# Weight loads of two attentions woven between modulation rows, with an earlier bias flip and token split

### What is the reference?

```python
def moba_attention(x, w_in, w_out, rel_bias):      # one block of 256 tokens, 8 heads of 128
    q, k, v = heads(x @ w_in)
    s = q @ k.T * Dh ** -0.5 + rel_t[:, t5_bucket(qpos - kpos)]
    return merge(softmax(where(qpos >= kpos, s, -inf)) @ v) @ w_out

def stick_breaking_attention(q, k, v): ...         # the attention of the first of the two layers
...
mod = silu(c) @ w_mod[L] + b_mod[L]                # 6 vectors of 1024; rows of w_mod summed ahead
```

### What was edited?

In `attention_loads` the second set of modulation rows is issued ahead of the waits for the first projection and the token split, and so ahead of the values of pair 1. The three parts of pair 2 are issued one by one between the loads of the third set. At p = 0 the first two parts of the output weights go between the loads of the fourth set, and pair 3 between those of the fifth. On TensorE, `flip_bias` is called ahead of `scores` and `turn_v` in the first step. On ScalarE, `tokens_high(0)` is called ahead of the wait for the written bias and its load.

```diff
@@ attention_loads(p)
                 pair_weights(p, 1, (1,))
+                mod_rows(p, 1)
                 sp.wait_ge(qkv_done, NG * p + 1)
                 sp.wait_ge(xlo_ready, p + 1)
                 pair_weights(p, 1, (2,))
                 part_used(p, 1)
-                pair_weights(p, 2)
-                mod_rows(p, 1)
-                mod_rows(p, 2)
+                mod_rows(p, 2, [lambda c=c: pair_weights(p, 2, (c,)) for c in range(3)])
+                mod_rows(p, 3, [] if p else [lambda n=n: out_weights(p, n) for n in range(2)])
                 part_used(p, 3)
-                pair_weights(p, 3)
-                mod_rows(p, 3)
-                mod_rows(p, 4, [] if p else [lambda n=n: out_weights(p, n) for n in range(2)])
+                mod_rows(p, 4, [lambda c=c: pair_weights(p, 3, (c,)) for c in range(3)])
                 mod_rows(p, 5, [] if p else [lambda n=n: out_weights(p, n) for n in range(2, 4)])
@@ step(p, g, half, s, first) on TensorE
                 if p == 0 and first:
                     turn_vectors()
+                    flip_bias()
                 scores(p, g, first)
                 turn_v(p, g, s)
-                if p == 0 and first:
-                    flip_bias()
@@ ScalarE
             columns(0)
+            tokens_high(0)
             act.wait_ge(bias_written, 16)
             act.dma_start(bias_tiles, ...).then_inc(bias_loaded, 16)
-            tokens_high(0)
```

### What did one profiled run look like?

One profiled execution on the slowest core, in us unless ns is written; L12 is line 12 of the kernel. 1 busy time (PEld: TensorE's weight loads), 2 busy tenths in 40 slices (PEclk: granted clock), 3 DMA queues, 4 the chain that ended last, 5 costly groups with the idle time before them and its releaser, 6 DMA issues.

```text
span 1799.8 us, 24597 instructions
## 1 busy us (share of the span) xinstructions
PE 1726.3 (96%) x9364; PEld 1038.7 (58%) x9364; DVE 852.0 (47%) x1444; ACT 506.5 (28%) x735; POOL 22.1 (1%) x68
## 2 busy tenths in 40 slices
PE   7999999999999999999999997999999989999997
PEld 6965333333333333333333335876999978769997
DVE  4854331322313223131313135764999668656675
ACT  4521111111111111111111115764343355443442
POOL 1000000000000000000000001000000000000000
PEclk9998999999999999999999998999999989999999
DMA  9898999999999999999999998763898368636652
GB/s 329 300 346 344 402 427 429 428 428 429 429 428 429 427 429 429 428 429 428 429 429 429 427 397 284 248 199 127 283 281 255 109 181 289 204 93 190 193 176 70
DMA packets 199554, 585.51 MB, mean 325 GB/s; under 512 B 10828, under 2 KB 151444, under 8 KB 174516
## 3 DMA queue, kind: packets, MB, share of 16 engines
q1 hardware_dynamic: 196416, 583.58, 84.3%
q10 hardware_dynamic: 3092, 1.30, 0.3%
HBM read 583.78 MB, written 1.08 MB: 325 GB/s over the span
## 4 chain that ended last, share of the span: by engine, by line
issue 98%; POOL 1%; POOLq 0%; DVE 0%; DVEq 0%
POOL stats L643 1%; POOLq L642 0%; DVE x_rows L1781 0%; POOLq L615 0%; DVE ps L1779 0%; DVEq L1780 0%; POOL mask_causal L616 0%; POOL mask_strict L616 0%; POOL identb L616 0%; POOL uinc L616 0%; POOL ustrict L616 0%; POOL ltri L616 0%; POOL flip L616 0%; POOLq L637 0%; POOL scratch L638 0%
## 5 line engine op out<-in xcount | busy, mean ns | idle before, releaser
L1903 DVE TENSOR_TENSOR scratch<-ps,scratch 128x512 f32<-128x512 f32 x32 | 22.2, 692 | 645.2 <-PE ps L1122 645.2
L1110 PE MATMUL ps<-big,scratch 128*64 128x512 f32 x1360 | 300.4, 594 | 13.6 <-DMA big<-in_moe_w_gate_up 12.8
L950 PE MATMUL ps<-x_split,w_split 128*128 128x256 f32 x1344 | 243.7, 283 | 0.1
L1110 PEld LDWEIGHTS ps<-big,scratch 128*64 128x64 f32 x1360 | 95.6, 137 | 213.5 <-issue 181.7
L950 PEld LDWEIGHTS ps<-x_split,w_split 128*128 128x128 f32 x1344 | 212.3, 192 | 3.6 <-DVE w_split L1549 0.5
L953 PE MATMUL ps<-x_split,w_split 128*128 128x256 f32 x672 | 190.4, 283 | 0.0
L1110 PE MATMUL ps<-weights_and_columns,scratch 128*64 128x512 f32 x688 | 152.3, 594 | 6.2 <-DMA weights_and_columns<-in_moe_w_gate_up 6.2
L722 PE MATMUL ps<-x_split,w_split 128*128 128x256 f32 x528 | 155.0, 294 | 3.2 <-DVE w_split L1554 2.6
L1139 PE MATMUL ps<-big,scratch 128*64 128x512 f32 x704 | 155.9, 595 | 0.0
L1438 ACT ACTIVATE scratch<-ps 128x1024 f32<-128x1024 f32 x32 | 32.8, 1024 | 436.5 <-PE ps L1110 436.5
L724 PE MATMUL ps<-x_split,w_split 128*128 128x256 f32 x528 | 149.4, 283 | 0.0
(11 more groups left out here) (340 smaller groups left out, 2164.8 us busy)
## 6 DMA issues: line engine op xcount, KB each, us to landing
big<-in_moe_w_gate_up SPq DMA_DIRECT2D x85, 2048.0 KB, 33.2
big<-in_moe_w_down SPq DMA_DIRECT2D x44, 2048.0 KB, 33.7
weights_and_columns<-in_moe_w_gate_up SPq DMA_DIRECT2D x41, 2048.0 KB, 31.9
weights_and_columns<-in_moe_w_down SPq DMA_DIRECT2D x20, 2048.0 KB, 36.2
scratch<-in_w_mod SPq DMA_DIRECT2D x56, 512.0 KB, 5.5
weights_and_columns<-in_w_ffn_gate SPq DMA_DIRECT2D x44, 512.0 KB, 4.1
weights_and_columns<-in_w_ffn_up SPq DMA_DIRECT2D x44, 512.0 KB, 5.4
weights_and_columns<-in_w_ffn_down SPq DMA_DIRECT2D x44, 512.0 KB, 5.5
```

The lines of the kernel that those rows point to most:

```text
L950: mm(bank(4 + 2 * s + c, T), hi[:, c, k, :].bitcast(F32R), xs[:, k, part, :].bitcast(F32R), start=(k == 0 and part == 0), stop=False, skip ...
L1110: last = mm(bank(n, HALF, slice(CAP * c, CAP * (c + 1))), xeT[:, k, :], w[k][:, c * D + n * HALF:c * D + (n + 1) * HALF], start=(k == 0), ...
```

### How fast was the old version?

| | |
|---|---|
| median of 3 | 1800.0 us (1799.26 to 1801.58) |
| profiled execution: its own time, its span | 1801.58 us, 1799.8 us |
| busy: PE, DVE, ACT | 1726.3 us (96%), 852.0 us (47%), 506.5 us (28%) |
| rate of transfers, first seven slices of 45 us | 329 300 346 344 402 427 429 GB/s |
| the same, slices 23 to 28 | 427 397 284 248 199 127 GB/s |
| PE busy from 30 to 70 us, from 70 to 80 us | all of it, 9.34 us |
| transfers from 20 to 40, 40 to 60 us | 350, 349; 262, 212 GB/s (in stretches of 10 us) |

### Faster or slower?

New time over old: 1.0167, so slower.

| | before | after |
|---|---|---|
| median | 1799.63 us (1798.77 to 1801.58, 4 runs) | 1830.07 us (1827.39 to 1831.91, 4 runs) |
| ratio, 95% interval | | 1.0167 (1.0149 to 1.0184) |
| span of the profiled execution | 1799.8 us | 1829.2 us |
| PE busy | 1726.3 us | 1735.0 us |

The changed kernel is 30 us slower.

What follows compares the result with a forecast made beforehand. TensorE, without gaps in the first attention from 30 us on, was taken as the bound. Flip 1.3, late values 2.5, mixing 1 and second attention 2.5 sum to 7.3 us: 1800.0 becomes 1807 us, range 1801.5 to 1814.

Steps and rivals of the forecast that it cites:

- the direction: Whole kernel: 1800.0 us becomes 1807 us; chances slower 0.78, within 0.2% 0.14, faster 0.08.
- The issue and landing time: Pair 1's values load: first attention, issued near 40.5, landed 47 to 48 us; second, issued at 1120, landed near 1127.
- The slack and the stall: Pair 1's values, split to probability turning: about 2 us of slack against 6 to 7 us; +2.5 us in each attention.
- The flip: First attention: moved ahead of scores and value turning, the bias flip waits idle for its load; +1.3 us.
- The earlier token split: First attention: it leaves TensorE, busy with the first projection, untouched.
- The mixed loads: First attention: pairs 2, 3 and output weights mix with modulation rows, holding VectorE ahead of the next split; +1 us.
- their stall near 73 us: First attention: a 0.7 us stall the mixing would remove, already credited in the +1 us.

### Why was the prediction wrong: the direction held, the load's waiter was the wrong one?

**What bounds the kernel, and the direction: right.** It was said that TensorE has no gaps in the first attention and that a stall there moves everything. The changed kernel is 1.67% (1.49 to 1.84%) slower, 30 us, and of the 21.4 us lost in the first attention nothing came back in the stages up to the second.

**Main cause.** The second set of modulation rows was put ahead of the values of weight pair 1. Each of its loads waits for a sum on VectorE; these sums start at 40.42 us (36.95 before), so the values are issued at 42.97 us instead of 24.24 us. ScalarE counts all three parts of a pair on one semaphore and waits for its full count of 48 per pair before it splits the *queries*. So the late values held the queries' split, the evacuation of the current step's values behind it, and TensorE, which turns them: 9.8 us idle in the first attention, 7.2 us in the second. With that move alone in the kernel of before, the time rose by 1.19% (1.02 to 1.35%), to 1822.8 us.

**The issue and landing time: right in kind, somewhat late.** In the first attention the forecast was an issue near 40.5 us and a landing at 47 to 48; the issue was at 42.97 us, and the split that waited for the load began at 51.62 us. The sums had slipped by 3.5 us with the flip, where 1.3 us were forecast, and the load took 8.6 us from its issue to that split, where 7 were forecast. In the second attention the forecast was 1120 and near 1127 us. Measured were 1141.35 and 1150.04 us, which is 1119.5 and 1128.1 us without the 21.9 us by which that attention began late.

**The slack and the stall: wrong, the step that failed.** The forecast took the split of the values as what waits for the load (41.00 us before), and TensorE's turning of the probabilities behind it as what stalls. It gave that path 2 us of slack, and so 2.5 us of stall in each attention. (With a landing 6 to 7 us late, 2 us of slack and 1.3 us of shift, its own numbers give 2.7 to 3.7 us.) The load was really needed by the split of the queries, 3 us earlier (38.08 us in the trace of before), and so by the evacuation of the values behind it (40.72 us), which TensorE turned at once, at 41.18 us: no slack. Measured, step 2 came 12.5 us further behind and the second attention 8.4 us, together 21 us where 5 were forecast.

With a semaphore for each part and all loads in the changed order, the whole kernel took 1814.5 us (+0.75%) instead of 1830. The 9.8 us stall was gone, and the path of the forecast appeared in its place: split of the values, softmax, turning of the probabilities, with a stall of 2.9 us. So about 12 of the 21 us came from the shared count: 9.2 in the first attention and about 3 in the second. For such a kernel the forecast of 2.5 us would have been near the 3.3 us lost in the first attention, and still half of the 5.4 us lost in the second, where TensorE then stood 3.7 us for its decay sums.

The Trainium skill, in DMA: Bandwidth & Descriptors, section "Why a DMA increments its semaphore by 16 and not by 1", says that when transfers in flight share a semaphore an intermediate count does not tell which has landed, and advises one semaphore for each slot in flight. That agrees with what the code does: with one counter for three parts only the sum of all three is a sound wait, and the runs show its price, 0.92% here.

**The idle clock: missed.** TensorE stood from 44.5 to 54.3 us, and its granted clock was 0.50 from 50 to 60 us, that is 1.2 GHz. Of the 12.5 us that step 2 lost, 9.8 are idle and 2.7 fit the 5.7 us of work at this level. The Trainium skill, in TensorE: Matmul & The Clock Gate, section "What's actually happening", has the clock at 1.2 GHz after idle time; the trace agrees.

**The flip: right in kind, too small.** The forecast was +1.3 us, by what now follows the flip. Measured are 3.2 us at the first step behind it: the load lands no sooner (28.71 us, 28.05 before), TensorE stands 3.1 us for it, and then the flip takes 5.37 us instead of 3.70, with a granted clock of 0.72 over it. How much of that clock is the move's doing stays open: the flip took 5.37 us in all three traces that have it in its new place, but in the three with it in its old place 3.70, 3.70 and 5.19 us. With this part and the earlier token split alone the kernel was 0.15% (0.04 to 0.25%) slower. The earlier token split was not run by itself. In the changed kernel it ran at 12.58 us instead of 17.45, and TensorE's first projection ended no sooner for it (24.7 against 24.2 us), as forecast.

**The mixed loads: too small.** The forecast was +1 us with their stall near 73 us credited. With the mixing alone the kernel took 1809.3 us, +0.46% (0.29 to 0.63%): ScalarE waited 3.7 us for pair 2 and 4.1 us for pair 3, for the same reason, since each wait is for the last part, and the last part now stands behind three waits for sums. In the changed kernel pair 3 cost 5.6 us; pair 2 only 1 us, as TensorE was already late.

Of the sum, 1.3 + 2.5 + 1 + 2.5 us, the terms measured in the changed kernel's trace are 3.2, 12.5, 5.7 and 8.4 us, 29.8 in all, near the 29.4 us between the two profiled executions.

### What carries over to other kernels?

Before a load is moved behind others, find every wait that counts it: a counter shared by several loads makes the first user of any of them wait for the last one issued. Then look at what stands behind that user in its engine's program order, because the bounding engine may wait on that and not on the data. Loads that may only go once a sum is done should not stand in one queue ahead of loads that are free to go.

### What did the runs show of the hardware?

An idle TensorE can cost more than its gap, but the same gap did not always do so. A gap of 9.8 us was followed by 5.7 us of work at a granted clock of 0.50, and 2.7 us were lost by it. A gap of 3.7 us in the second attention, with one semaphore for each part, was followed by a clock of 0.50 from 1142 to 1144 us. A gap of 2.9 us in the first attention of the same execution was followed by full clock.

The eight matmul records of the bias flip took 3.70 us in two traces, with 1.04 and 1.05 us of idle before them. In four they took 5.19 to 5.37 us, with a clock of 0.50 for some 3 us and 0.6, 1.5, 2.8 and 3.1 us of idle just before them. So the idle time just before does not tell the two cases apart, and what does stays open.

The first projection of the second attention, behind a gap of 10.4 us in every kernel, took 10.60 us in one profiled execution and 12.15 to 12.75 us in the others, so a difference of 2 us there says nothing of a change.
